# Eighteen matmuls of constants around each pair of modulation slabs in layer 0

**Trace summary.** One profiled execution on the slowest core, in us unless ns is written; L12 is line 12 of the kernel. 1 busy time (PEld: TensorE's weight loads), 2 busy tenths in 40 slices (PEclk: granted clock), 3 DMA queues, 4 the chain that ended last, 5 costly groups with the idle time before them and its releaser, 6 DMA issues.

```text
span 3142.8 us, 53302 instructions
## 1 busy us (share of the span) xinstructions
PE 2950.2 (94%) x22444; PEld 2720.7 (87%) x22444; DVE 1131.0 (36%) x1628; ACT 922.9 (29%) x1346; POOL 238.5 (8%) x381
## 2 busy tenths in 40 slices
PE   4799997988989898999999999999999999899998
PEld 3688886977878897989989898989989898799998
DVE  4334442232232434433334343333434243433422
ACT  3244443232332322223223232322323232311221
POOL 1010000000000000001010100101010010110111
PEclk8899997988989898899999999999999999999999
DMA  9953332654645343325253443435343442655442
GB/s 319 325 160 115 113 114 75 183 150 151 187 147 163 105 138 100 116 85 168 85 174 105 135 133 109 154 89 167 95 152 115 128 152 81 198 166 168 116 136 64
DMA packets 525813, 442.86 MB, mean 141 GB/s; under 512 B 12255, under 2 KB 492021, under 8 KB 525056
## 3 DMA queue, kind: packets, MB, share of 16 engines
q1 hardware_dynamic: 485664, 300.30, 33.3%
q0 software_dynamic: 39808, 139.43, 12.6%
q10 hardware_dynamic: 144, 0.07, 0.0%
HBM read 370.36 MB, written 72.51 MB: 141 GB/s over the span
## 4 chain that ended last, share of the span: by engine, by line
PE 84%; DMA 5%; DVE 4%; ACT 4%; issue 3%; POOL 0%; ACTq 0%; DVEq 0%; SPq 0%; POOLq 0%
PE PJ L1481 66%; DMA W_raw<-in_ada_w_even 3%; PE X L1884 2%; PE X L1463 2%; PE AD L1498 2%; PE X L1878 2%; PE X L1851 1%; PE X L1835 1%; ACT W_hi L594 1%; PE X L1826 1%; DMA work<-in_state_gla 1%; PE X L1771 1%; PE X L1498 1%; PE X L1778 1%; PE X L1491 1%
## 5 line engine op out<-in xcount | busy, mean ns | idle before, releaser
L1481 PE MATMUL PJ<-act_hi,W_hi 128*128 128x272 f32 x5920 | 1736.1, 293 | 40.4 <-DVE act_lo L1299 22.4
L1481 PE MATMUL PJ<-act_lo,W_hi 128*128 128x272 f32 x5920 | 1713.9, 290 | 0.0
L1481 PE MATMUL PJ<-act_hi,W_lo 128*128 128x272 f32 x5920 | 1712.3, 289 | 0.0
L1481 PEld LDWEIGHTS PJ<-act_hi,W_hi 128*128 128x128 f32 x5920 | 1123.9, 190 | 86.5 <-issue 64.7
L1481 PEld LDWEIGHTS PJ<-act_lo,W_hi 128*128 128x128 f32 x5920 | 1124.4, 190 | 2.8
L1481 PEld LDWEIGHTS PJ<-act_hi,W_lo 128*128 128x128 f32 x5920 | 1121.6, 189 | 0.0
L992 DVE TENSOR_TENSOR W_lo<-W_raw,W_hi 128x2048 fp32r<-128x2048 f32 x185 | 423.8, 2291 | 522.8 <-ACT W_hi L594 516.2
L594 ACT ACTIVATE W_hi<-W_raw 128x2048 fp32r<-128x2048 f32 x185 | 352.9, 1908 | 263.7 <-PE PJ L1481 244.7
L598 ACT ACTIVATE tiles<-PJ 128x272 f32<-128x272 f32 (+1 forms) x224 | 88.9, 397 | 1029.1 <-PE PJ L1481 1028.5
L1381 DVE SCALAR_TENSOR_TENSOR W_raw<-W_raw,work,X 128x512 f32<-128x512 f32 x128 | 90.0, 745 | 143.7 <-PE X L1835 143.7
L1498 PE MATMUL AD<-W_raw,cs 128*32 128x256 f32 x1280 | 90.8, 432 | 17.9 <-DMA W_raw<-in_ada_w_even 13.1
(11 more groups left out here) (341 smaller groups left out, 2159.0 us busy)
## 6 DMA issues: line engine op xcount, KB each, us to landing
W_raw<-in_w_in_odd SPq DMA_DIRECT2D x96, 1024.0 KB, 5.8
W_raw<-in_ada_w_even SPq DMA_DIRECT2D x24, 2048.0 KB, 9.7
W_raw<-in_ada_w_odd SPq DMA_DIRECT2D x24, 2048.0 KB, 8.4
W_raw<-in_w_in_even SPq DMA_DIRECT2D x40, 1024.0 KB, 11.0
W_raw<-in_state_ret POOLq DMA_DIRECT2D x64, 512.0 KB, 6.6
out<-W_raw POOLq DMA_DIRECT2D x64, 512.0 KB, 3.2
W_raw<-in_w_out_odd SPq DMA_DIRECT2D x32, 1024.0 KB, 5.9
W_raw<-in_w_out_even SPq DMA_DIRECT2D x16, 1024.0 KB, 5.8
```

What stands on the lines that cost most here:

```text
L1481: last = mm(PJ[:, c, 0:HALF], w[:, par, k], x[:, k, c * HALF:(c + 1) * HALF], start=(k == 0 and a == 0), stop=(k == KT - 1 and a == 2))
```

**Timings so far.**

| | us |
|---|---|
| median of three runs | 3147.58 |
| lowest and highest run | 3136.74 to 3150.88 |
| the profiled execution | 3144.75 |
| its span (first to last instruction) | 3142.8 |
| PE busy | 2950.2 (94%) |
| PE weight loads busy | 2720.7 (87%) |
| DVE busy | 1131.0 (36%) |
| ACT busy | 922.9 (29%) |
| mean granted TensorE clock | 0.955 of full |

**Reference program.**

```python
def ada_norm(x, c, ada_w, ada_b, norm_g):
    mod = jax.nn.silu(c) @ ada_w + ada_b
    shift, scale, gate = jnp.split(mod, 3, axis=-1)
    h = rms_norm(x, norm_g) * (1 + scale[:, None]) + shift[:, None]
    return h, gate[:, None]

def even_layer(x, c, ...):
    h, gate = ada_norm(x, c, ada_w, ada_b, norm_g)
    qa, ka, va, ga, qb, kb, vb, gb, lr = split_cols(h @ w_in, EVEN_SPLITS)
    ...
```

**Change tried.** A helper `keep_running(count)` issues `count` matmuls with the constant `ones` (128 x 128) as weights and the constant `ident` (128 x 128) moving, into the first 128 columns of bank 3 of `X`. Nothing reads the result. In each pass of the loop six of them stand ahead of the even slab's product and twelve ahead of the odd slab's product, so 18 in each of 7 passes, 126 in all. They wait for nothing but the first one, which waits until DVE has copied the last x tile out of bank 3 (`xd` at 10). The modulation work beside the later projections is not touched.

```diff
             ada_slabs_select(0)
+            def keep_running(count):
+
+                for _ in range(count):
+                    mm(X[:, 3, 0:128], ones[:, :], ident[:, :], start=True, stop=True)
+
+            pe.wait_ge(s["xd"], 10)
             for i in range(1, 8):
+                keep_running(6)
                 ada_slab(i, 0)
+                keep_running(12)
                 ada_slab(i, 1)
                 ada_slabs_select(i)
                 if i == 1:
```

**Predicted.** Slab loads on full DMA engines were taken to bound the first stage. Last load 2.2 us late plus 0.4 us for store sharing, no clock gain: 3147.6 + 2.6 = 3150.2 us, range 3140 to 3161.

**Effect.**

| | before | after |
|---|---|---|
| median of 15 runs each | 3145.48 us | 3154.61 us |
| lowest and highest | 3136.74 to 3153.41 | 3148.66 to 3163.88 |
| profiled execution, its span | 3144.75, 3142.8 | 3153.75, 3151.8 |

The account below looks back on a forecast made before the run.

Parts of the forecast that it names:

- one pass at half clock: Rival: one of the passes of pairs 5 to 7 at half clock, the rest mixed; +8 us, 3155.6 us; chance 0.10.
- The price of a constant: One constant matmul on PE takes 0.245 us at full clock and 0.46 us at half clock.
- Pair 4's six on the path: Six constants ahead of pair 4's even row product delay the next slab's issue and the queue behind by 1.5 us.
- Pair 2: Constants ahead of pair 2's row product: 2.8 us more at half clock, about 1 us reaching the DMA queue (0 to 2.3).
- The sharing with the stores: Residual stores and the last slab's load share bytes half and half; longer overlap costs 0.4 us, up to 1.2.
- The passes of pairs 5 to 7: PE's pass of 12.4 us nearly ties with 12.0 us of loads; at most 0.4 us a pass, taken as zero.
- The clock at the last slab: After 5 us without work the clock falls again ahead of the last slab; the 2.9 us gain does not come.
- The clock elsewhere: Constants win a full clock at pairs 5 and 6, row products 1.93 us, but in front of loads; no gain taken.
- The rival of a kept clock: Constants keep the clock full at the last slab: 2.6 - 2.9, about -0.3 us, 3147.3 us; chance 0.27.
- that of PE as the bound: At pairs 5 to 7 PE's half-clock pass of 22.9 us exceeds 12 us of loads; about 3178 us; chance 0.04.

Follow-up runs that it names:

- late stores: POOL's two residual stores issued when the last slab has landed: in the changed kernel 1.0004, in the kernel before 0.9988, both against the kernel before.

**Why the prediction was right, and where its size was off.**

The time, 3154.6 us, is in the range of 3140 to 3161, and the sign was right, with no difference beyond 0.5% forecast at 0.93. The size was not: 2.6 us forecast against 7 to 13 measured. That the time is in the range all the same is in part luck: its upper end was set by a rival, one pass at half clock (3155.6 us and 5 us of scatter), which did not come about. By its steps:

- **The price of a constant** was right: 0.245 and 0.46 us forecast, 0.24 and 0.45 measured.
- **Pair 4's six on the path** was right: 1.5 us forecast, 1.43 measured, in front of idle DMA engines.
- **Pair 2** was mis-sized, because I followed its constants only on the queue of loads ("about 1 us of it reaches the DMA queue"). On that queue the step held: the slabs of pair 3 are taken 2.4 us later, of which 1.1 stood ahead of pair 2. But the constants also hold back a modulation, and behind it stood DVE's norms and a weight split for which the first products wait. The products were on the chain of the earlier trace rows (83.24 us), which the prediction read as going from one load to the next, with row products alone between them. With it the last load was issued 6.2 us late, not 2.2. Part of this is scatter: the first products of before start at 81.5, 82.9 and 83.5 us in its three profiles, those with all constants at 84.0, 85.1 and 86.1. By the means of all profiles the last load is 4.3 us late.
- **The sharing with the stores** is the step that failed. I had the stores and the load share the bytes half and half, and took 0.4 us for it, 1.2 at most. That the stores come nearer to the load was foreseen (1.7 us, 0.7 measured), its price was not. The rows show packet for packet, which is 4 to 1 in bytes, and the load then lasts until its slowest DMA engine is through. The 13.92 against 12.74 us, by which the step judged the stores harmless, compare two loads that differ in more: the one of 12.74 was issued into the gap in which DMA stood still. With late stores the last load takes 11.55 us before and 10.54 in the changed kernel. The last load is longer by 6 to 9 us for it, more than half of the loss of the stage: the kernels with 6 and with 18 of the 126 constants have it too, and late stores take it away.
- **The passes of pairs 5 to 7** tie with the loads, as forecast: from the row product of pair 4 to that of pair 7 it takes 37.85 us (134.60 - 96.75) against 38.56 (129.28 - 90.72).
- **The clock at the last slab** was at half, as forecast, with a pause of 9.6 us in front and not 5. It rose again at about 153 us, 4 us after work resumed, where it had stayed low for 11 us before, and the tail was 1.9 us shorter. That is not the constants' doing: in the changed kernel's second profile it rose at about 158 us, 9 us after work resumed, and the tail is no shorter than in two of the three of before (12.05 against 11.9).
- **The clock elsewhere**: the constants do what they are for. From 65 to 142 us it is full throughout. I called that worthless, since loads decide there. By the table it is worse than that: a full clock at pair 6, which comes without constants too, goes with stores that are nearer to the last load.

The rival of a kept clock did not come about, nor that of PE as the bound.

**What to carry to other kernels.**

Work put in front of a wait costs nothing only where the wait is still open when the work is through; look at each place where it isn't, and follow it through every engine that the delayed instruction releases, not through the nearest queue alone. Where a large store is issued close behind a load that others wait for, a step is hidden: ask what happens if the one or the other moves by a microsecond, and tie the store to the load's landing instead. Filling a wait paid less here than removing it: moving two row products and two stores gave 0.22%, and the constants on top gave nothing that could be measured.

**What was new about the hardware.**

- Two queues share the DMA engines by packets and not by bytes: 151 against 150 packets in 2 us, 0.66 MB against 0.15. A load with packets of 1 KB falls from 0.35 to 0.08 MB/us beside stores with packets of 4.35 KB, while the sum of both rises from some 350 to some 410 GB/s.
- A load lasted as long as the slowest of its 16 DMA engines (by its 16 closing packets): in the changed kernel 15 had ended by 143.3 us and the last at 148.5, with 42 packets of 1 KB after 142 us.
- Stores issued by POOL moved their first packet 3.4 to 5.1 us after the start of their issue (4.6 us before, 4.8 in the changed kernel).
- A load of 2 MB took 10.5 us with no stores beside it in the changed kernel with late stores, 13.9 with the stores issued 2.28 us after it (0.31 MB left at their first packet) and 19.8 to 23.2 with the stores at 1.56 us (0.56 to 1.58 MB left).
- Matmuls of constants that nobody reads count for the clock: with 18 in each pass it was at 2.4 GHz from about 65 to 142 us in the changed kernel's trace, a stretch in which it fell four times before (at about 70, 100, 107 and 121 us). It fell again in the pause that began at 139.4 us.
